# Order of the first loads, split of the first weight chunk by halves, and the exponentials' sum of the cross heads on GpSimd, in a four-layer transformer kernel

### What does this kernel compute?

```python
# layers 0 and 1
h = rms_norm(x, attn_norm[l])
proj = h @ w_in[l]
...
# layers 2 and 3 (the cross heads)
s = jnp.einsum("bshd,bmhd->bhsm", q, k).astype(jnp.float32) * (1.0 / math.sqrt(XA_HD))
p = jax.nn.softmax(s, axis=-1)
o = jnp.einsum("bhsm,bmhd->bshd", p.astype(v.dtype), v)
...
x = x + jnp.concatenate([y_mix, y_mem], axis=-1) @ w_out[layer]
```

### What was edited?

The queue now issues `vec`, the first weight chunk, x in four loads of two rows each, the constants, two small tables, the second chunk, the positions and then the other chunks. GpSimd splits the first chunk half by half (high and low of the first half, then of the second), and TensorE starts its first tile on the first half. The two small matmuls for the bias table come after `lead_pair` instead of ahead of it; ScalarE copies the constants after its x rows instead of before. In the cross heads GpSimd adds the two key tiles of `pt` (one 128 x 512 addition for a head), and TensorE multiplies that sum with the ones once instead of twice. There GpSimd also does `mixed` of head hd-2 before the weight chunk that it splits at head hd, instead of after it.

```diff
+        pt_sum = [ts[:, :], nt[:, 2, :]]
...
-            sp.dma_start(cst[:, 0:C_HOT], a["const"]).then_inc(ld_cst, 16)
-            sp.dma_start(vec[:, :], a["vec"]).then_inc(ld_vec, 16)
-            sp.dma_start(x[:, :, :], a["x"].rearrange("(k p) t -> p k t", p=P)).then_inc(ld_x, 16)
-            sp.dma_start(cst[0:32, C_HOT:N_CONST], a["distance"]).then_inc(ld_hot, 16)
-            sp.dma_start(posi[:, :], a["positions"].partition_broadcast(P)).then_inc(ld_pos, 16)
-            sp.dma_start(relb[0:32, 0:SWA_HEADS], a["rel_bias"]).then_inc(ld_relb, 16)
...
-            weights(segs[0][0], segs[0][1], segs[0][2])
+            arr, n, nblk = segs[0]
+            sp.dma_start(vec[:, :], a["vec"]).then_inc(ld_vec, 16)
+            weights(arr, 1, nblk)
+            for i in range(KT // 2):
+                rows_i = a["x"][2 * i * P:2 * (i + 1) * P, :].rearrange("(k p) t -> p k t", p=P)
+                sp.dma_start(x[:, 2 * i:2 * i + 2, :], rows_i).then_inc(ld_x[i], 16)
+            sp.dma_start(cst[:, 0:C_HOT], a["const"]).then_inc(ld_cst, 16)
+            sp.dma_start(cst[0:32, C_HOT:N_CONST], a["distance"]).then_inc(ld_hot, 16)
+            sp.dma_start(relb[0:32, 0:SWA_HEADS], a["rel_bias"]).then_inc(ld_relb, 16)
+            weights(arr, 1, nblk, 1)
+            sp.dma_start(posi[:, :], a["positions"].partition_broadcast(P)).then_inc(ld_pos, 16)
+            weights(arr, n - 2, nblk, 2)
...
+                if early:
+                    for half in range(2):
+                        pool.wait_ge(hi_done, high(half))
+                        low(2 * half).then_inc(hi_done, 1)
+                        low(2 * half + 1).then_inc(w_ready if half else half_ready, 1)
+                        hi.up()
...
+            def summed(hd):
+                if hd >= 2:
+                    pool.wait_ge(ready[5], bk.filled(5, hd - 2))
+                for b in (2, 3):
+                    pool.wait_ge(free[b], bk.emptied(b, hd))
+                pt = pts["xa"][hd % 2]
+                pool.tensor_tensor(pt_sum[hd % 2], pt[:, 0:T], pt[:, T:2 * T], ALU.add).then_inc(sum_ready, 1)
...
+                    if m.name == "xa":
+                        if hd >= 2:
+                            mixed(m.vrow(hd - 2), m.tile(hd - 2))
+                        if hd < m.heads:
+                            summed(hd)
                     if hd == chunk_at:
                         split_all(1, BLOCKS)
...
-                    if hd >= 2:
+                    if hd >= 2 and m.name != "xa":
                         mixed(m.vrow(hd - 2), m.tile(hd - 2))
...
             def in_a(first):
                 lead_pair(claim(0), claim(1), chunk())
+                if first:
+                    bias_rows()
                 norm_sums(True)
...
-                        for j in range(keys):
-                            last = pe.matmul(ps[5][:, :], ones[:, :], pt[:, j * T:(j + 1) * T],
-                                             start=j == 0, stop=j == keys - 1)
-                        last.then_inc(ready[5], 1)
+                        pe.wait_ge(sum_ready, sumr.up())
+                        pe.matmul(ps[5][:, :], ones[:, :], pt_sum[hd % 2], start=True, stop=True).then_inc(ready[5], 1)
```

More of the change, by code:

```diff
@@ L436, in build @@
         free = [sem(f"free{b}") for b in range(8)]
-        ld_x, ld_vec, ld_cst, ld_pos = sem("ld_x"), sem("ld_vec"), sem("ld_cst"), sem("ld_pos")
+        ld_x = [sem(f"ld_x{i}") for i in range(KT // 2)]
+        ld_vec, ld_cst, ld_pos = sem("ld_vec"), sem("ld_cst"), sem("ld_pos")
+        half_ready = sem("half_ready")
         ld_hot = sem("ld_hot")
@@ L458, in build @@
         max_ready, dg_ready, mix_out = sem("max_ready"), sem("dg_ready"), sem("mix_out")
+        sum_ready = sem("sum_ready")
         up_ready = sem("up_ready")
@@ L625, in _, with split @@
             g = 0
-            def split(s, nblk, first=False, slot_done=None):
+            def split(s, nblk, first=False, slot_done=None, early=False):
                 full[s].n += 16
@@ L641, in split, with high, low @@
                 lo_s = wl[s][:, 0:nblk, :].rearrange("p b n -> p (b n)")
-                halves = (slice(0, n // 2), slice(n // 2, n))
-                for part in halves:
+                def high(half):
+                    part = slice(half * n // 2, (half + 1) * n // 2)
                     pool.tensor_scalar(hi_s[:, part], raw[s][:, part], 1.0, 1.0, ALU.mult, ALU.mult).then_inc(hi_done, 1)
[L645 to L648, removed]
+                    return hi.up()
+                def low(j):
                     part = slice(j * n // 4, (j + 1) * n // 4)
[L650 to L654, removed]
+                    return pool.tensor_tensor(lo_s[:, part], raw[s][:, part], hi_s[:, part].bitcast(F32), ALU.subtract)
+                if early:
[4 more added lines that the diff above has]
+                        hi.up()
+                else:
+                    high(0)
+                    high(1)
+                    pool.wait_ge(hi_done, hi.at(-1))
+                    low(0).then_inc(hi_done, 1)
+                    low(1).then_inc(hi_done, 1)
+                    pool.wait_ge(hi_done, hi.at())
+                    low(2).then_inc(hi_done, 1)
+                    low(3).then_inc(w_ready, 1)
+                    hi.up(3)
                 split_out.up()
@@ L668, in split_all @@
                     for c in range(n):
-                        split((s0 + c) % 2, nblk, g + c < 2, slot_done)
+                        split((s0 + c) % 2, nblk, g + c < 2, slot_done, g + c == 0)
                 else:
@@ L812, in _ @@
             dgr = Count(dg_ready, kept)
+            sumr = Count(sum_ready, kept)
             mixr = Count(mixed_ready, kept)
@@ L831, in chunk @@
                 nonlocal g, fresh
-                pe.wait_ge(w_ready, wr.up())
+                if g == 0:
+                    pe.wait_ge(half_ready, wr.up())
+                else:
+                    pe.wait_ge(w_ready, wr.up())
                 g += 1
@@ L850, in lead_pair @@
                 for j, b in enumerate((b0, b1)):
+                    if j and g == 1:
+                        pe.wait_ge(w_ready, wr.at())
                     for k in range(KT - 1):
@@ L903, in claim, with bias_rows, in_a @@
                 return tt % 4
[L906 to L915, removed]
+            def bias_rows():
+                pe.wait_ge(consts_ready, 1)
+                pe.wait_ge(ld_relb, 16)
+                pe.wait_ge(ld_hot, 16)
+                for half in range(2):
+                    pe.matmul(ps[4 + half][0:SWA_HEADS, 0:384], relb[0:32, 0:SWA_HEADS],
+                              cst[0:32, C_HOT + 384 * half:C_HOT + 384 * (half + 1)],
+                              start=True, stop=True).then_inc(ready[4 + half], 1)
+                bk.close({4: 1, 5: 1})
+            def in_a(first):
                 lead_pair(claim(0), claim(1), chunk())
+                if first:
+                    bias_rows()
                 norm_sums(True)
@@ L1292, in _ @@
                 if kind == "A":
-                    s_pool = in_a()
+                    s_pool = in_a(l == 0)
                     bias_loaded[0] += 48
@@ L1369, in square_rows @@
                 hr.n += 1
+            sc.wait_ge(ld_vec, 16)
+            for k in range(KT):
+                sc.wait_ge(ld_x[k // 2], 16)
+                if k >= 2:
+                    sc.wait_ge(h_ready, hr.at(-1))
+                fn(h[:, k, 0, :], x[:, k, :], ACT.Copy, scale=col("attn0", k)).then_inc(h_hi_ready, 1)
+                fn(sq[:, k % 2, :], x[:, k, :], ACT.Square).then_inc(square_ready, 1)
+                hr.n += 1
             sc.wait_ge(ld_cst, 16)
-            sc.wait_ge(ld_vec, 16)
             for dst, c0 in ((ident, C_IDENT), (ones, C_ONES), (ident_r, C_IDENT), (anti_r, C_ANTI), (neg_ones_r, C_ONES),
@@ L1379, in _ @@
             last.then_inc(consts_ready, 1)
[L1380 to L1386, removed]
             sc.wait_ge(turns_ready, 1)
@@ L1756, in _ @@
             dve.wait_ge(ld_vec, 16)
-            dve.wait_ge(ld_x, 16)
             dve.memset(ssq[:, :], 0.0).then_inc(dve_step, 1)
@@ L1760, in _ @@
             for k in range(KT):
+                dve.wait_ge(ld_x[k // 2], 16)
                 normed_rows(k, "attn0")
```

### Where does the old version spend its time?

The page is one execution under the profiler, slowest core; times in us unless marked ns, Lnnn a source line. Parts: engine busy times, 40 slices in busy tenths (PEclk is TensorE's granted clock), DMA queues, the critical chain, the costliest instruction groups (busy, mean ns, idle before and its releaser), DMA issues.

```text
span 2530.8 us, 29132 instructions
## 1 busy us (share of the span) xinstructions
PE 2378.3 (94%) x10786; PEld 1915.5 (76%) x10786; DVE 1113.7 (44%) x1306; ACT 495.5 (20%) x926; POOL 1685.3 (67%) x1370
## 2 busy tenths in 40 slices
PE   5978999999997899999999799999999898999999
PEld 4766788888766678888887568888877675888887
DVE  7674543322367444332248645215344443550440
ACT  3245111110124511111011511001111163110000
POOL 5465677777746567777776668767775554776774
PEclk9988999999998899999999899999999999999999
DMA  4300122222320012222232122222222200222222
GB/s 143 113 17 17 61 89 99 99 83 93 114 98 24 17 67 85 98 99 85 92 122 100 39 79 83 100 100 100 98 102 84 84 17 17 95 95 96 97 100 83
DMA packets 37840, 207.88 MB, mean 82 GB/s; under 512 B 3532, under 2 KB 10316, under 8 KB 16888
## 3 DMA queue, kind: packets, MB, share of 16 engines
q1 hardware_dynamic: 37752, 206.70, 23.5%
HBM read 204.55 MB, written 2.13 MB: 82 GB/s over the span
## 4 chain that ended last, share of the span: by engine, by line
PE 59%; DVE 4%; POOL 2%; ACT 2%; issue 1%; DVEq 0%; POOLq 0%; ACTq 0%
PE ps L822 18%; PE ps L827 18%; PE ps L826 18%; POOL wl L650 1%; PE ps L1184 1%; PE ps L895 1%; PE ps L1158 1%; ACT rt L1334 1%; DVE nt L1702 0%; DVE t L1710 0%; DVE nt L1710 0%; POOL wh L644 0%; POOL act L722 0%; PE ps L1159 0%; PE ps L1160 0%
## 5 line engine op out<-in xcount | busy, mean ns | idle before, releaser
L650 POOL TENSOR_TENSOR wl<-raw,wh 128x512 fp32r<-128x512 f32 (+1 forms) x776 | 1049.3, 1384 | 0.0
L644 POOL TENSOR_SCALAR wh<-raw 128x1024 fp32r<-128x1024 f32 (+1 forms) x388 | 430.7, 1130 | 597.1 <-PE ps L822 469.9
L822 PE MATMUL ps<-h,wh 128*128 128x512 f32 x1576 | 617.3, 392 | 21.8 <-POOL wl L650 9.2
L827 PE MATMUL ps<-h,wl 128*128 128x512 f32 x1576 | 613.9, 390 | 0.0
L826 PE MATMUL ps<-h,wh 128*128 128x512 f32 x1576 | 613.8, 389 | 0.0
L822 PE MATMUL ps<-act,wh 128*128 128x512 f32 x1120 | 437.9, 391 | 3.1 <-POOL act L722 2.1
L826 PE MATMUL ps<-act,wh 128*128 128x512 f32 x1120 | 436.3, 390 | 0.0
L827 PE MATMUL ps<-act,wl 128*128 128x512 f32 x1120 | 436.2, 389 | 0.0
L822 PEld LDWEIGHTS ps<-h,wh 128*128 128x128 f32 x1576 | 296.2, 188 | 91.3 <-issue 26.3
L826 PEld LDWEIGHTS ps<-h,wh 128*128 128x128 f32 x1576 | 296.2, 188 | 62.0 <-issue 1.0
L827 PEld LDWEIGHTS ps<-h,wl 128*128 128x128 f32 x1576 | 296.1, 188 | 61.8
(11 more groups left out here) (339 smaller groups left out, 2824.9 us busy)
## 6 DMA issues: line engine op xcount, KB each, us to landing
raw<-w_gu SPq DMA_DIRECT2D x44, 1024.0 KB, 4.8
raw<-w_up SPq DMA_DIRECT2D x32, 1024.0 KB, 4.8
raw<-w_down_b SPq DMA_DIRECT2D x32, 1024.0 KB, 4.9
raw<-w_down_a SPq DMA_DIRECT2D x32, 704.0 KB, 4.0
raw<-w_in_a SPq DMA_DIRECT2D x14, 1024.0 KB, 4.9
raw<-w_in_f SPq DMA_DIRECT2D x13, 1024.0 KB, 4.9
raw<-w_in_r SPq DMA_DIRECT2D x11, 1024.0 KB, 4.9
raw<-w_out_a SPq DMA_DIRECT2D x8, 1024.0 KB, 7.7
```

The costliest lines, as they stand in the source:

```text
L644: pool.tensor_scalar(hi_s[:, part], raw[s][:, part], 1.0, 1.0, ALU.mult, ALU.mult).then_inc(hi_done, 1)
L650: ins = pool.tensor_tensor(lo_s[:, part], raw[s][:, part], hi_s[:, part].bitcast(F32), ALU.subtract)
L822: first = pe.matmul(out, w_hi, v_hi, start=start, stop=False)
L827: return pe.matmul(out, w_lo, v_hi, start=False, stop=stop)
```

### How fast was the old version?

| | us |
|---|---|
| measured time, median of 3 (lowest to highest) | 2533.02 (2532.95 to 2538.74) |
| the profiled execution: its own time | 2532.64 |
| the profiled execution: span | 2530.8 |
| TensorE matmul busy | 2378.3 (94%) |
| GpSimd busy | 1685.3 (67%) |
| VectorE busy | 1113.7 (44%) |
| ScalarE busy | 495.5 (20%) |

### What was expected?

Three places, each bound by a different wait: x row 6 at the start, GpSimd's mixed in the third layer, TensorE's denominators in the fourth. 5 + 3.7 + 5 = 13.7 us saved, so 2519.3 us, range 2510 to 2526.

### Did it help?

The edit hardly moved the run time (-0.27%).

The changed kernel took 2528.27 us (median of 11 runs, 2523.13 to 2529.46) against 2534.22 us before in the same session: a ratio of 0.9973, 95% interval 0.9965 to 0.9981. It is faster, by about 6.8 us of 2533 going by the ratio (the two medians lie 6.0 us apart). The forecast of 2519.3 us (13.7 us saved) had the direction right; the measured time lies above its range, which ended at 2526.

The account below looks back on a forecast made before the run.

Parts of the forecast that it names:

- 5 us at the start: Start: x row 6 near 27 us wins about 6.5 us, bias matmuls give back about 1.4; net 5 us.
- 5 in the third layer: Third layer's cross heads: mixed ahead of the chunk split frees about 4.5 us; with paybacks and smaller gains, about 5 us.
- 3.7 in the fourth: Fourth layer's cross heads: half of each 1.88 us denominator goes, 0.94 us times four heads, 3.7 us.
- the halved denominators: Cross heads: half of TensorE's 1.88 us denominator goes, 0.94 us a head; in the third layer they give some.
- the forecast's slower rival: Both cross stages: GpSimd's sums and delayed splits hold TensorE, 3 us a head over eight heads; 2552 us, chance 0.02.
- the later split and the recurrence's slot take some back: Third layer: delayed chunk split and recurrence's slot reduce the 4.5 us freed by early mixed; no separate size given.

### Why was the prediction wrong in size?

The forecast was a sum of three wins, 5 us at the start, 5 in the third layer and 3.7 in the fourth: 13.7 us. Measured were 6.8 us (ratio 0.9973 [0.9965, 0.9981], and 0.9974 in a second session). The main cause of the shortfall is that in the third layer GpSimd's queue holds the critical path, so that the sums put on GpSimd cost 2.0 to 2.5 us there instead of winning something: this layer won 0.6 us, 4.4 us less than forecast, of 6.9 us missing in all.

**The step that failed is the third layer.** `mixed` is GpSimd's splitting of a finished result out of one of the two slots of `sq`, which frees the slot; the chunk split is its 10 us of work on a weight chunk of the output projection. The forecast said that doing `mixed` ahead of the chunk split frees TensorE for some 4.5 us, and that the halved denominators about make up for what the later split and the recurrence's slot take back: 5 us together. The stage from the second layer's last result to the third layer's first projection result took 185.7 us before and 185.1 after: 0.6 us. All four combinations were measured (every figure is the stage's length in one profile; up to the start of head 0's values all eight profiles agree within 0.2 us, so the differences arise behind it):

| third layer's stage, us | `mixed` behind the split | `mixed` ahead of it |
|---|---|---|
| TensorE sums both key tiles | 185.7 (kernel before), 186.0 (new start alone) | 182.7 |
| GpSimd adds, TensorE sums once | 188.2 | 185.1 and 185.1 (changed kernel twice), 185.2 (old start), 184.7 (TensorE kept busy at the start) |

The early `mixed` is worth 3.0 to 3.5 us in either row, and not 4.5. The sums on GpSimd cost 2.0 to 2.5 us in either column. The forecast's sum counted the additions as a gain on TensorE and as nothing on GpSimd. But from head 0's values to the end of the stage GpSimd is busy for 41.2 of 48.5 us in the changed kernel and TensorE for 32.2. Only the forecast's slower rival had priced GpSimd's sums, at 3 us a head in both layers with the delayed splits; they cost 2.0 to 2.5 us in the third layer as a whole and nothing in the fourth. The timeline of the changed kernel shows it, GpSimd and VectorE from head 0's sum to behind the chunk split at head 2:

```profile
1429.91 1.44 POOL L766 TENSOR_TENSOR ts<-pt 128x512 f32<-128x512 f32 x1 [0.24 <-POOL kl L703]
1430.25 2.18 DVE L1995 TENSOR_TENSOR_SCAN nt<-ra,nt 128x512 f32<-128x512 f32 x1
...
1439.74 1.90 POOL L766 TENSOR_TENSOR nt<-pt0b 128x512 f32<-128x512 f32 x1 [0.24 <-POOL kl L703]
1440.62 1.57 DVE L1746 TENSOR_TENSOR sq<-nt,rg 128x512 f32<-128x512 f32 x1
1442.28 0.62 POOL L707 TENSOR_SCALAR act<-sq 128x512 fp32r<-128x512 f32 x1 [0.64 <-DVE sq L1746]
...
1446.69 1.59 POOL L766 TENSOR_TENSOR ts<-pt 128x512 f32<-128x512 f32 x1
...
1448.25 3.39 POOL L653 TENSOR_SCALAR wh<-raw 128x1024 fp32r<-128x1024 f32 x2
...
1451.61 6.70 POOL L658 TENSOR_TENSOR wl<-raw,wh 128x512 fp32r<-128x512 f32 x4
...
1452.21 0.69 DVE L1746 TENSOR_TENSOR sq<-ps,rt 128x512 f32<-128x512 f32 x1
...
1458.40 1.41 POOL L707 TENSOR_SCALAR act<-sq 128x512 fp32r<-128x512 f32 x1
1459.89 1.26 POOL L743 TENSOR_TENSOR act<-sq,act 128x512 fp32r<-128x512 f32 x1
...
1461.29 1.10 DVE L1746 TENSOR_TENSOR sq<-nt,rg 128x512 f32<-128x512 f32 x1 [1.89 <-POOL act L743]
1461.94 1.57 POOL L743 TENSOR_TENSOR act<-sq,act 128x512 fp32r<-128x512 f32 x1
...
1463.64 0.69 DVE L1746 TENSOR_TENSOR sq<-ps,rt 128x512 f32<-128x512 f32 x1 [1.25 <-POOL act L743]
```

Of the kernel before, the rows that answer to VectorE's operations at 1430.25 and 1440.62 and to the split:

```profile
1430.90 1.23 DVE L1951 TENSOR_TENSOR_SCAN nt<-ra,nt 128x512 f32<-128x512 f32 x1
...
1440.33 0.69 DVE L1702 TENSOR_TENSOR sq<-nt,rg 128x512 f32<-128x512 f32 x1
...
1443.30 2.92 POOL L644 TENSOR_SCALAR wh<-raw 128x1024 fp32r<-128x1024 f32 x2 [0.22 <-POOL act L722]
```

While head 0's sum (1.44 us) runs, VectorE's scan of the recurrence takes 2.18 us instead of 1.23; while head 1's (1.90 us) runs, its product of two tiles takes 1.57 us instead of 0.69. From head 0's values to head 1's it is 11.8 us instead of 9.7, and in all eight profiles 11.5 to 11.8 with the sums on GpSimd and 9.7 to 9.9 without. Head 2's sum (1.59 us) stands ahead of the chunk split, which now runs from 1448.25 to 1458.3 instead of from 1443.30 to 1452.9. The early `mixed` freed only one of the two slots of `sq`. The other holds the third recurrence result, whose `mixed` still stands behind the split; VectorE works in order, so its fourth recurrence result waits for that (1.89 us), head 2's product then for the next `mixed` (1.25 us), and TensorE waits 8.59 us before head 3. The wait moved from head 2 to head 3. With the sums back on TensorE in this layer alone the split begins 3.6 us after head 1's values instead of 4.7, the wait before head 3 is 6.39 us, and the stage takes 182.7 us; that kernel took 2520.74 us against 2532.52 (ratio 0.996 [0.9946, 0.9974]). The stage accounts for 2.4 us of its lead over the changed kernel (2525.58 us in the same session); most of the rest arose in the first two layers, where both kernels have the same code. TensorE's clock can have a small part in this: from head 0's values on it was granted 0.82 in the changed kernel and 0.88 in this one. But up to head 3's values TensorE waits for VectorE before each head, and 3.0 us of difference have built up by then (1.8 by head 1's values, 1.2 more by head 3's); behind them 0.6 us are made good. The forecast named two of these paybacks ("the later split and the recurrence's slot take some back") and set them too low, and it put down as a gain what the sums cost.

That VectorE is slow while GpSimd runs agrees with a row of the Trainium skill, "GPSIMD Engine Reference", section 1: the SBUF interfaces are shared with VectorE, with contention for VectorE's instructions that have two SBUF inputs. The trace has 1.57 us against 0.69 for the same operation on two SBUF tiles, and 0.69 us in the middle of the chunk split for a product with one of its inputs in a TensorE bank (1452.21).

**The start: mechanism right, size 4.0 instead of 5 us.** x comes in eight rows of 128 x 512 (0 to 7), and TensorE can run the long dense part only when row 6 is ready. The forecast said that this row and not the first matmul sets the win, at 6.5 us less 1.4 for the two small matmuls of the bias table, which now stand behind the pair of tiles. Row 6 came 5.2 us earlier (28.43 against 33.62): VectorE began 4.4 us earlier (10.35 against 14.71; the forecast had 4), but three rows (4, 5 and 6) passed VectorE while GpSimd split the second chunk, at 2.9 to 3.3 us each, and the forecast had two there. The bias matmuls took 1.4 us. Two more things were left out. The 30 matmuls behind row 6 took 9.1 us, where they had taken 6.9 (33.62 to 40.55): TensorE's granted clock was 0.50, the lower level of 1.2 GHz, from 28.4 to 32.9 us, after a stretch in which it had been busy 8.4 of 15.4 us, with waits of 1.74, 2.40 and 1.71 us ahead of rows 4, 5 and 6. With TensorE kept busy between the rows by repeated products the clock was 1.00 there, the 30 took 7.0 us and the following stages came 1.7 us earlier. In the five profiles without them they took 8.4 to 9.2 us, with records 0.43 us apart at first, also in the four whose clock row reads 1.00 there. The Trainium skill, "TensorE: Matmul & The Clock Gate", Part 1, says that the default state is throttled and activity releases the throttle; the trace agrees, with records 0.43 us apart behind the waits and 0.23 us further on in the dense work. In the other direction, the kernel before had a wait that went away: TensorE stood 2.21 us ahead of its third chunk until VectorE had emptied a bank, which now happens in time: VectorE begins the products that empty the first two banks at 50.02 us instead of 54.74. The row of the kernel before:

```profile
55.58 0.47 PE L822 MATMUL ps<-h,wh 128*128 128x512 f32 x1 [2.21 <-DVE cq L1702]
```

GpSimd's split of the fourth chunk begins when TensorE takes up the third, so it marks the net. In the kernel before, then in the changed one:

```profile
56.24 2.07 POOL L644 TENSOR_SCALAR wh<-raw 128x1024 fp32r<-128x1024 f32 x2 [4.91 <-issue]
```

```profile
52.27 2.50 POOL L653 TENSOR_SCALAR wh<-raw 128x1024 fp32r<-128x1024 f32 x2 [2.31 <-issue]
```

5.2 (row 6) - 2.2 (slow matmuls) - 1.4 (bias matmuls) + 2.2 (bank wait gone) gives 3.8; the rows say 4.0 (56.24 to 52.27). With the start's part of the change alone the kernel took 2529.66 us against 2532.72, about 4 us saved by its ratio of 0.9984.

**The fourth layer: right in mechanism, 0.86 us a head instead of 0.94.** GpSimd splits no chunk between these heads and had time to spare (busy 12.9 of 21 us); the loop of matmuls, reciprocal and product went from 5.84 to 4.98 us a head, about 3.4 us for four. Seen over the whole stretch from the layer's last value projection to the first projection result, six profiles with this part of the change won 3.8, 1.7, 1.7, 4.3, 1.7 and 3.3 us, the lower ones with 17 us of half clock in 2050 to 2140 us and the others with 7 to 10. Whether the change has a part in these longer stretches of half clock is not shown.

**The rest.** The traces' terms add up to 4.0 + 0.6 + 1.7 to 3.8 = 6.3 to 8.4 us, and the ratio of the runs says 6.8. The two profiled executions lie only 3.5 us apart (spans 2530.8 and 2527.3), so a pair of traces can't be read to better than some 3 us in total; the half-clock stretches of code that the change doesn't touch differ from one profile to the next. Between 560 and 901 us, in the second layer, the changed kernel lost 2.9 us of its lead; so it did in its second profile and in the start's part alone, while kernels with the same code there and a lead of 5.3 to 7.4 us went from a win of 0.3 to a loss of 1.0, and the cross heads' part alone, with no lead, lost 3.4. Whether this hangs on how far ahead the kernel is or is chance stays open, and so it stays open whether a part of the start's win is given back there.

### What carries over to other kernels?

Before work is moved from one engine to another, ask of each stage which engine's queue the critical wait stands behind. The same move, one addition on GpSimd for one multiplication on TensorE, won 0.86 us a head where GpSimd had time to spare and lost 2.0 to 2.5 us in the stage where its in-order queue also carried the weight split and the slot-freeing copies. When a wait on a two-slot buffer is removed for one user, follow the other slot at once: here the wait reappeared one head later. And an earlier first matmul is worth only what the last input's arrival allows (5.2 us of 13.6 here), less what the dense work behind sparsely fed rows takes longer (up to 2.2 us).

### What did the runs show of the hardware?

- After a stretch in which TensorE was busy 8.4 of 15.4 us, the next 4.5 us of dense matmuls ran at a granted clock of 0.50 (0.43 us from start to start instead of 0.23). With the gaps filled by repeated products it was 1.00, and the next stage came 1.7 us earlier, although TensorE did 36 matmuls more. Near the start the clock row of a profile can read 1.00 while the records lie 0.43 us apart, as in four other profiles here; the spacing of the records is the safer reading.
- A 128 x 512 addition on GpSimd took 1.26 us when VectorE had no operation on two SBUF tiles beside it and 1.44 to 1.90 us when it had; VectorE's product of two tiles took 1.57 us instead of 0.69 in the same moment, and its scan 2.18 instead of 1.23.
- Runs of one kernel lay 6 to 9 us apart (2529.3 to 2538.6 for the kernel before in one session), and the profiles of kernels with the same code in the second layer's attention differed there by up to 3.8 us, with 38 to 51 us of half clock in it.
